# Fewer landing slots in the layers, early loads of expert units in the dense layer, and 2,048-column runs for narrow gate and up

### What is the reference?

```
x: (1, 256, 1024) float32; D_FF = 3584, 8 experts, top 2; two layers
layer 0, 1:  x = x + W_out [ retention | block attention | chunked gMLP ] (rmsnorm(x) @ w_in)     w_in 1024 x 3200
layer 0:     x = x + (silu(h @ w_gate) * (h @ w_up)) @ w_down            h = rmsnorm(x), dense
layer 1:     for e in range(8):
                 x = x + gate[:, e] * (silu(h @ we_gate[e]) * (h @ we_up[e])) @ we_down[e]
result:      rmsnorm(x)
```

### What was edited?

In the layers (the first 78 units) only 4 of the raw slots and 3 of the high buffers are used. The other four raw slots and three high buffers take the first seven units of expert job 0; SyncE issues those loads inside the dense layer, one ahead of every fourth dense unit (`EARLY_AT`). The order of the next places changes with it: masks first, then the slots and buffers of the last layer units as they become free (`ROUTER_SLOTS`). In the narrow jobs, gate and up are now cut in chunks of 2,048, 1,024 and 512 columns: the first has 8 units each of one row block x 2,048 columns (8 KB a row), the second 4 units of 4 KB rows, the third 2 units of 2 KB rows. The down units are as before. Silu, product, transposes and the gather for the next wide job move to the places that fit the new order. The matmuls stay 512 columns wide (256 in the last chunk), and the wide jobs do not change.

```diff
--- before.py
+++ after.py
@@ -38,6 +38,7 @@
 
 UNIT = 2048
 RAW_SLOTS, SPLIT_SLOTS = 8, 6
+LAYER_RAW, LAYER_SPLIT = 4, 3
 IN_CHUNKS = -(-IN_WIDTH // BANK)
 IN_AT_COLUMN = [c * (IN_WIDTH // (8 * IN_CHUNKS)) * 8 for c in range(IN_CHUNKS)] + [IN_WIDTH]
 IN_WIDTHS = [b - a for a, b in zip(IN_AT_COLUMN, IN_AT_COLUMN[1:])]
@@ -108,7 +109,12 @@
 
 
 WIDE = job_units("G0 U0 G1 U1 D0 D1 G2 U2 G3 U3 D2 D3 D4 D5 D6")
-NARROW_JOB = job_units("G0 U0 G1 U1 G2 D0 D1 U2 G3 U3 D2 D3 D4 D5 D6")
+
+
+NARROW_JOB = ([(kind, 0, h) for kind in ("gate", "up") for h in range(8)] + [(kind, 1, h) for kind in ("gate", "up") for h in range(4)]
+              + [("down", c, h) for c in range(4) for h in range(2)] + [(kind, 2, h) for kind in ("gate", "up") for h in range(2)]
+              + [("down", c, h) for c in range(4, FF_CHUNKS) for h in range(2)])
+NARROW_COLUMNS, NARROW_AT = (2 * BANK, BANK, BANK // 2), (0, 2 * BANK, 3 * BANK)
 JOB_UNITS = len(WIDE)
 
 
@@ -122,10 +128,10 @@
 WIDE_TURN_AFTER, WIDE_PARTS_AT = (12, 20, 32, 36), (16, 25, 36, 40)
 WIDE_SLOTS_AFTER, WIDE_SLOTS_AT, NARROW_GATHER_AFTER = 25, 29, 38
 
-NARROW_SILU_AT, NARROW_PRODUCT_AT = (4, 12, 20, 30), (8, 16, 28, 32)
-NARROW_TURN_AFTER, NARROW_COPY_AT = (9, 17, 29, 33), (10, 18, 30, 34)
+NARROW_SILU_AT, NARROW_PRODUCT_AT = (8, 20, 34), (16, 24, 36)
+NARROW_TURN_AFTER, NARROW_COPY_AT = (17, 25, 37), (18, 26, 38)
 NARROW_Y_AT, NARROW_ADD_AT = 0, (6, 11)
-NARROW_SLOTS_AFTER, NARROW_SLOTS_AT, WIDE_GATHER_AFTER = 24, 25, 35
+NARROW_SLOTS_AFTER, NARROW_SLOTS_AT, WIDE_GATHER_AFTER = 27, 27, 39
 WIDE_GATHER_BANKS = (7, 3)
 
 LAYER_UNITS = len(IN_UNITS) + len(OUT_UNITS)
@@ -135,18 +141,22 @@
 MOE_AT = OUT_AT[1] + len(OUT_UNITS)
 
 NORM_TURNED, OUT_TURNED, JOBS_TURNED = (0, 9, 13, 22), (4, 17), 26
-assert JOB_UNITS % SPLIT_SLOTS == 0 and MOE_AT % SPLIT_SLOTS == 0 and DENSE_AT % SPLIT_SLOTS == 0
+assert JOB_UNITS % SPLIT_SLOTS == 0 and DENSE_AT % LAYER_SPLIT == 0
 
 
 
 MASK_SLOTS = [RAW_SLOTS + k for k in range(3)]
 LATE_SLOT, H_SLOT, ROWS_SLOT = (MASK_SLOTS[-1] + k for k in (1, 2, 3))
-SLOT_ORDER = [(MOE_AT + k) % RAW_SLOTS for k in range(RAW_SLOTS)] + MASK_SLOTS + [LATE_SLOT, H_SLOT, ROWS_SLOT]
+LENT = [ROWS_SLOT + 1 + k for k in range(SPLIT_SLOTS)]
+EARLIER_SLOTS = [n % LAYER_RAW for n in range(MOE_AT)]
+OUT_RAW = EARLIER_SLOTS[-len(OUT_UNITS):]
+OUT_SPLIT = [LENT[n % LAYER_SPLIT] for n in range(MOE_AT - LAYER_SPLIT, MOE_AT)]
+EARLY_SLOTS = list(range(LAYER_RAW, RAW_SLOTS)) + LENT[LAYER_SPLIT:]
+EARLY_AT = [2 + 4 * k for k in range(len(EARLY_SLOTS))]
+ROUTER_SLOTS = MASK_SLOTS + OUT_RAW[:2] + OUT_SPLIT[:1] + [LATE_SLOT, OUT_RAW[2], OUT_SPLIT[1], OUT_RAW[3], OUT_SPLIT[2], H_SLOT, ROWS_SLOT]
+SLOT_ORDER = [s for s in EARLY_SLOTS + ROUTER_SLOTS if s not in LENT]
 JOB_SLOTS = 3 * SLOT_ORDER
-LENT = [ROWS_SLOT + 1 + k for k in range(SPLIT_SLOTS)]
-FIRST_SLOTS = (SLOT_ORDER[:-2] + LENT + SLOT_ORDER[-2:] + SLOT_ORDER + LENT + SLOT_ORDER + LENT[:2] + 2 * SLOT_ORDER)
-FIRST_LOADS = len(SLOT_ORDER) + len(LENT)
-EARLIER_SLOTS = [n % RAW_SLOTS for n in range(MOE_AT)]
+FIRST_SLOTS = EARLY_SLOTS + ROUTER_SLOTS + SLOT_ORDER + LENT + SLOT_ORDER + LENT[:2] + 2 * SLOT_ORDER
 assert len(JOB_SLOTS) == len(WIDE) == len(NARROW_JOB) == len(FFN) and len(FIRST_SLOTS) == 2 * JOB_UNITS
 ALL_SLOTS = EARLIER_SLOTS + FIRST_SLOTS
 
@@ -316,6 +326,10 @@
         def slot(t, s, n):
             return t[:, s * UNIT:s * UNIT + n]
 
+        def high_slot(s):
+
+            return s % LAYER_SPLIT if s < MOE_AT else (s - MOE_AT) % SPLIT_SLOTS
+
         def slot_of(s, job=None):
 
             if job is None:
@@ -351,7 +365,7 @@
         def weight_parts(s, k, lo=0, n=BANK, width=BANK, job=None):
 
             a = k * width + lo
-            hi = (s % SPLIT_SLOTS) * UNIT + a
+            hi = high_slot(s) * UNIT + a
             return w_hi[:, hi:hi + n], low_place(s, job)[:, a:a + n]
 
         def turned_block(b, parts):
@@ -397,16 +411,29 @@
 
         def narrow_columns(m):
 
-            return BANK if m < WIDTH_UNITS else BANK // 2
+            return NARROW_COLUMNS[m]
 
         def narrow_product(m):
 
-            return gate_s[:, (m % 2) * BANK:(m % 2) * BANK + narrow_columns(m)]
+            at = BANK if m == 2 else 0
+            return gate_s[:, at:at + narrow_columns(m)]
+
+        def narrow_sums(m, up):
+
+            at = (2 * up + m // 2) * BANK
+            return ps_all[:, at:at + narrow_columns(m)]
+
+        def narrow_turned_at(m):
+
+            at = (6 + m // 2) * BANK
+            return ps_all[:, at:at + narrow_columns(m)]
 
         def narrow_block(c, kk):
 
-            at = kk * P + (c % 2) * NARROW if c // 2 < WIDTH_UNITS else (kk % 2) * P + (kk // 2) * NARROW
-            return narrow_act[:, (c // 2) * BANK + at:(c // 2) * BANK + at + NARROW]
+            m, b = (0, 4 * c + kk) if c < 4 else (1, 4 * (c - 4) + kk) if c < 6 else (2, kk)
+            half = narrow_columns(m) // P
+            at = NARROW_AT[m] + (b % half) * P + (b // half) * NARROW
+            return narrow_act[:, at:at + NARROW]
 
         def wide_done(passes):
 
@@ -427,8 +454,8 @@
 
                     distance = earlier[:s][::-1].index(earlier[s]) + 1
                     sp.wait_ge(unit_used, n - distance + 1)
-                elif earlier[s] in LENT:
-                    sp.wait_ge(unit_used, MOE_AT - SPLIT_SLOTS + LENT.index(earlier[s]) + 1)
+                elif earlier[s] in OUT_SPLIT:
+                    sp.wait_ge(unit_used, MOE_AT - LAYER_SPLIT + OUT_SPLIT.index(earlier[s]) + 1)
                 elif earlier[s] == RAW_SLOTS:
                     sp.wait_ge(att_out, 2 * HEADS)
                     sp.wait_ge(ret_decayed, 2 * HEADS)
@@ -469,19 +496,31 @@
 
             def load_dense(n0, gate, up, down):
                 for i, (kind, c, h) in enumerate(FFN):
+                    if i in EARLY_AT:
+                        load_first(EARLY_AT.index(i))
                     if kind == "down":
                         load(n0 + i, n0 + i, UNIT, 2, rows_of(down, (4 * c + 2 * h) * P, 2, 0, D_MODEL))
                     else:
                         load(n0 + i, n0 + i, UNIT, 4, rows_of(gate if kind == "gate" else up, h * 4 * P, 4, c * BANK, BANK))
 
-            def job_source(unit, gate, up, down):
+            def job_source(unit, gate, up, down, narrow=False):
 
                 kind, m, h = unit
                 parts = unit_parts(unit)
+                if narrow and kind != "down":
+                    cols = 2 * NARROW_COLUMNS[m]
+                    parts = UNIT // cols
+                    return parts, rows_of(gate if kind == "gate" else up, h * parts * P, parts, 2 * NARROW_AT[m], cols)
                 if kind == "down":
                     r0 = (4 * m + 2 * h) * P
                     return parts, down[r0:r0 + 2 * P, :].rearrange("(p k) n -> p k n", k=2)
                 return parts, rows_of(gate if kind == "gate" else up, h * parts * P, parts, m * 2 * BANK, UNIT // parts)
+
+            first = [ins[w][0] for w in ("l1_we_gate", "l1_we_up", "l1_we_down")]
+
+            def load_first(i):
+
+                load(MOE_AT + i, MOE_AT + i, UNIT, *job_source(NARROW_JOB[i], *first, narrow=True))
 
             sp.dma_start(x_res[:, 0, :], x_d[0:P, :]).then_inc(x_landed[0], 16)
             load_mixer_in(0)
@@ -490,9 +529,8 @@
             load_mixer_in(1)
             load_mixer_out(1)
 
-            first = [ins[w][0] for w in ("l1_we_gate", "l1_we_up", "l1_we_down")]
-            for i in range(JOB_UNITS):
-                load(MOE_AT + i, MOE_AT + i, UNIT, *job_source(NARROW_JOB[i], *first))
+            for i in range(len(EARLY_SLOTS), JOB_UNITS):
+                load_first(i)
 
             def expert_weights(job):
 
@@ -508,14 +546,14 @@
                 for i in range(JOB_UNITS):
                     place, landed, _ = raw_place(MOE_AT + i, job)
                     sp.wait_ge(unit_used, n0 + (i - len(SLOT_ORDER) + 1))
-                    parts, src = job_source(units[i], *weights)
+                    parts, src = job_source(units[i], *weights, narrow=units is NARROW_JOB)
                     sp.dma_start(place.rearrange("p (k n) -> p k n", k=parts), src).then_inc(landed, 16)
 
             sp.wait_ge(jobs_ready, 1)
             second = expert_weights(1)
             for i in range(JOB_UNITS):
                 n = MOE_AT + JOB_UNITS + i
-                load(n, n, UNIT, *job_source(NARROW_JOB[i], *second))
+                load(n, n, UNIT, *job_source(NARROW_JOB[i], *second, narrow=True))
             n_pairs = sp.value_load(jobs_i[0:1, N_PAIRS_AT:N_PAIRS_AT + 1], min_val=FIRST_PAIRS, max_val=MAX_PAIRS)
             with sp.Fori(1, n_pairs) as pair:
                 load_job(2 * pair, 2 * JOB_UNITS * pair + MOE_AT, WIDE)
@@ -562,11 +600,11 @@
                 cols = unit_columns(s)
                 place, landed, count = raw_place(s, job)
                 act.wait_ge(landed, count)
-                if used is None and s >= SPLIT_SLOTS:
-                    used = s - SPLIT_SLOTS + 1
```

(85 more changed lines are left out.)

### What did one profiled run look like?

How to read it: one execution, slowest core, us unless ns; L and a number is a source line. 1 busy time by engine, 2 the same in 40 slices (tenths; PEclk the granted TensorE clock), 3 DMA queues, 4 the chain that set the end, 5 groups by cost and what they waited for, 6 DMA issues and landing times.

```text
span 1358.6 us, 16158 instructions
## 1 busy us (share of the span) xinstructions
PE 1273.3 (94%) x6437; PEld 874.0 (64%) x6437; DVE 653.0 (48%) x602; ACT 515.2 (38%) x447; POOL 21.9 (2%) x25
## 2 busy tenths in 40 slices
PE   5999999999999978998789999979999998999996
PEld 5987788888878963432348885337887345888332
DVE  4566644444466663000039991109984115986101
ACT  4364443333354441000038760018763005865001
POOL 0000000000000030000000000000000000000000
PEclk9999999999999989999999999998999998999999
DMA  9743465555455369999999999999999999999995
GB/s 360 239 154 128 155 206 190 192 189 189 141 189 183 121 248 413 408 411 413 406 413 413 404 416 409 407 416 409 409 414 409 412 411 409 412 408 412 410 401 223
DMA packets 123173, 439.92 MB, mean 324 GB/s; under 512 B 7136, under 2 KB 21472, under 8 KB 108512
## 3 DMA queue, kind: packets, MB, share of 16 engines
q1 hardware_dynamic: 122096, 435.75, 83.1%
q10 hardware_dynamic: 1008, 3.15, 0.6%
HBM read 437.82 MB, written 1.05 MB: 323 GB/s over the span
## 4 chain that ended last, share of the span: by engine, by line
PE 79%; DMA 13%; SPq 3%; DVE 3%; ACT 2%; issue 1%; POOL 0%; POOLq 0%; ACTq 0%; DVEq 0%
PE ps_all L1289 19%; PE ps_all L1291 19%; PE ps_all L1290 19%; PE ps_all L1644 16%; DMA raw<-in_l_we_gate 6%; DMA rows_sb<-in_l_we_down 2%; DMA late<-in_l_we_up 2%; SPq L512 2%; DMA masks<-in_l_we_up 1%; DMA raw<-in_l_we_up 1%; DVE raw_lo L819 1%; PE ps_all L1562 1%; SPq L443 1%; PE ps_all L1683 1%; DVE rows_sb L830 1%
## 5 line engine op out<-in xcount | busy, mean ns | idle before, releaser
L819 DVE TENSOR_TENSOR raw_lo<-raw,lent_lo 128x2048 fp32r<-128x2048 f32 (+2 forms) x150 | 332.7, 2244 | 168.5 <-ACT lent_lo L569 168.5
L569 ACT ACTIVATE lent_lo<-raw 128x2048 fp32r<-128x2048 f32 (+2 forms) x150 | 276.0, 1876 | 59.6 <-DMA raw<-in_l_we_gate 44.6
L1289 PE MATMUL ps_all<-raw_lo,h_all 128*128 128x512 f32 (+2 forms) x512 | 199.4, 389 | 9.7 <-DVE h_all L835 5.0
L1291 PE MATMUL ps_all<-lent_lo,h_all 128*128 128x512 f32 (+2 forms) x512 | 196.6, 384 | 0.0
L1290 PE MATMUL ps_all<-lent_lo,h_all 128*128 128x512 f32 (+2 forms) x512 | 196.4, 384 | 0.0
L1644 PE MATMUL ps_all<-raw,narrow_rows 128*64 128x512 f32 (+1 forms) x784 | 149.0, 526 | 9.2 <-DMA raw<-in_l_we_up 4.4
L1290 PE MATMUL ps_all<-lent_lo,job_lo 128*128 128x512 f32 x336 | 133.3, 397 | 0.0
L1291 PE MATMUL ps_all<-lent_lo,narrow_rows_lo 128*128 128x512 f32 x336 | 133.3, 397 | 0.0
L1289 PEld LDWEIGHTS ps_all<-raw_lo,h_all 128*128 128x128 f32 x512 | 97.2, 190 | 28.5 <-DVE h_all L835 6.2
L1644 PEld LDWEIGHTS ps_all<-raw,narrow_rows 128*64 128x64 f32 x784 | 53.9, 137 | 95.8 <-issue 70.8
L717 ACT ACTIVATE narrow_act<-ps_all 128x512 f32<-128x512 f32 (+1 forms) x20 | 10.9, 544 | 256.0 <-PE ps_all L1620 256.0
(11 more groups left out here) (270 smaller groups left out, 1495.9 us busy)
## 6 DMA issues: line engine op xcount, KB each, us to landing
raw<-in_l_we_gate SPq DMA_DIRECT2D x68, 1024.0 KB, 18.7
raw<-in_l_we_up SPq DMA_DIRECT2D x62, 1024.0 KB, 16.9
raw<-in_l_we_down SPq DMA_DIRECT2D x54, 1024.0 KB, 17.2
masks<-in_l_we_gate SPq DMA_DIRECT2D x30, 1024.0 KB, 18.4
masks<-in_l_we_down SPq DMA_DIRECT2D x29, 1024.0 KB, 19.4
raw<-in_l_w_in SPq DMA_DIRECT2D x24, 912.0 KB, 5.1
raw<-in_l_w_gate SPq DMA_DIRECT2D x14, 1024.0 KB, 5.1
raw<-in_l_w_up SPq DMA_DIRECT2D x14, 1024.0 KB, 5.2
```

Of the source, the lines that this page charges most:

```text
L569: nc.scalar.activation(slot(w_hi, s % SPLIT_SLOTS, cols), place[:, 0:cols], ACT.Copy).then_inc(hi_ready, 1)
L819: v.tensor_tensor(low_place(s, job)[:, 0:cols], raw_place(s, job)[0][:, 0:cols], slot(w_hi, s % SPLIT_SLOTS, cols), ALU.subtract).then_inc ...
L1289: mm(dst, a_hi, b_lo, start=start, stop=False)
L1291: return mm(dst, a_hi, b_hi, start=False, stop=stop)
```

### How long did it take before?

| what | value |
| --- | --- |
| time, median of 3 runs | 1359.92 us (1358.83 to 1360.51) |
| the profiled execution | 1360.43 us, its span 1358.6 us |
| TensorE (PE) busy | 1273.3 us, 94% |
| VectorE (DVE) busy | 653.0 us, 48% |
| ScalarE (ACT) busy | 515.2 us, 38% |
| DMA | 439.92 MB, mean 324 GB/s |

### Did it help?

Change in run time: -0.63%.

The changed kernel takes 1351.0 us (median of 4 runs, 1349.29 to 1353.43) against 1360.22 us before, in the same round of runs: a ratio of 0.9937, 95% interval 0.9924 to 0.9950, so about 8.6 us faster (9.2 between the two medians). A second set of 5 runs gave 1351.73 us against 1359.68 us, a ratio of 0.9942 (0.9929 to 0.9956).

What follows compares the result with a forecast made beforehand. TensorE was taken to bound the layers and the DMA the rest; -11.5 (units landed earlier) + 2 (restart) - 4.7 (longer runs) + 2 (layers) = -12 us, so 1347.5 us, range 1341 to 1355.

Steps and rivals of the forecast that it cites:

- What bounds the kernel: TensorE in the layers; behind them the DMA, 410 GB/s at share 1.02 from 518 to 1338 us.
- Not 18 us of seven units, for 20 places are all there are: By 518 us all 20 places have landed instead of about 15.5: 4.5 units, 11.5 us saved.
- The places run full, and restarting the DMA costs about 2 us: Around the first reuse at 518 us, the DMA idles with all places full; restarting it costs an estimated 2 us.
- Runs of 8 KB save 4.7 us: In narrow jobs 3, 5, 7 and 1, 64 units in longer runs save 0.07 us each, 4.7 us.
- 2 us lost in the layers: Four landing slots and three high buffers suffice for dense units; 2 us lost in all, allowed for the mixers.

Runs made afterwards that it cites:

- second trace: The changed kernel itself, unaltered, run again beside three other variants on the same chip: 1351.73 us, trace span 1349.3 us.
- first trace: The changed kernel as first measured against the kernel before: 1351.0 us, trace span 1351.6 us.

### Why was the prediction right in its direction and range, and off in three terms?

The forecast was 1347.5 us, 12 us faster; the kernel came out at 1351.0 us, 8.6 us faster by the ratio and 9.2 by the medians, inside the range of 1341 to 1355. The main cause of what was measured: before the change the DMA, which sets the end from 495 us on, stood nearly idle between 470 and 495 us (share 0.31), and about 5 of the 20 places had not been filled when the first expert unit was used. With seven places taken from the layers and a new order of places it runs there (share 0.81, or 1.01 where no expert load was issued before the last layer load), and all 20 are filled. With the new places and their order alone, and the narrow jobs as before, the kernel took 1354.6 us, 5.1 us less. The longer runs of the narrow jobs alone took it to 1356.3 us, 3.4 us less.

Whether the seven places or the new order fill the DMA is open. The idle DMA was not only short of free places: the three mask places were free by about 470 us (the changed kernel loads them at 470.23 and 468.91 us in its two traces), but the old order asked for them only at 495.34 us, behind raw slots that were still in use, and for all six high buffers after that. Three units are 7.7 us of DMA time (3 x 2.56), an estimate of what loading the masks first could have brought without taking any slot from the layers. No run has the new order with the old 8 slots and 6 buffers.

**What bounds the kernel: right.** Before, the DMA moved 410 GB/s at share 1.02 from 518 to 1338 us, and the time follows the bytes still to come when the first expert unit is used.

**"Not 18 us of seven units, for 20 places are all there are": right.** By 518 us the changed kernel's mean is 206 GB/s against 196, 5.2 MB or 5 units more, 12.7 us of DMA time where 11.5 were forecast. That the early hour is not what counts was shown by issuing no expert load in the dense layer at all: 1350.5 us, the same time.

**"The places run full, and restarting the DMA costs about 2 us": the step that failed.** The prediction priced the restart alone. The full places cost 6.5 to 7.7 us: from 518 to 560 us the DMA moves 332 and 344 GB/s in two traces against 407 before. The restart itself, from the issue of the first load of the second lap to 525 us, is 1.8 and 2.0 us of that, as estimated. Two things were put at nothing. One is the wait until the first unit has been used, 1.7 and 1.0 us behind 518 us, with all 20 places taken. The other, 4.2 and 3.4 us between 525 and 560 us, is for the most part the order of the places in the second lap. The queue of loads waits strictly in order. Behind the four raw slots of units 0 to 3 it asks for the mask place of unit 7, while the lent buffers of units 4 to 6, which come free sooner, are asked for only as the 38th to 40th load. Hence the gap of several us in the queue up to 533.6 us. With the second lap in the order of the first, a change of one line, the DMA is full from 525 us on and the kernel took 1347.4 us, 4.3 us less. With the old slots in the layers such a gap costs nothing: with the new narrow jobs alone the queue stood from 538.8 to 551.8 us and the DMA's share of 518 to 560 us was 1.02, because its loads had been issued well ahead of its work.

**"Runs of 8 KB save 4.7 us": about right as a rate, but not all of it arrived.** Job 1's first units, 8 KB a row, now move at 423 GB/s, where the same job's gate units moved 409 GB/s in 4 KB rows. The row is that of the changed kernel's second trace:

```profile
600.00:615.00 15.00, 15.00 (x70) 5.06 (x66) 1.22 (x1) 1.02 (x1) 0.00 (x0) 1.00 1.02 423
```

From 560 to 1320 us the changed kernel moved 413 GB/s in both traces against 410 before, 5.6 us over 760 us; rates rounded to 1 GB/s leave that open by 2 us, and 4.7 lies inside. With the new narrow jobs alone the kernel gained 3.4 us, and its end carries 1.3 us more than before (9.6 us against 8.3 from the fall of the DMA's rate to the last unit's end): together 4.7. On a rate that grows with the run the Trainium skill's page "DMA: Bandwidth & Descriptors", section "Why small descriptors are slow (HBM only)", states a fixed overhead of about 3 bus cycles of 32 bytes for each packet. By it an estimate is 3/131 of the time at 4 KB and 3/259 at 8 KB, 1.1% between them. The traces have 2.9 to 3.4%: the direction agrees, the size is larger, and the measurement decides.

**A step that was missing: the end.** The new order puts the last gate and up units later, and with them the gather for the next job, behind unit 39 of 42 instead of 35. In the last job its 2.85 us stand between the last units, and TensorE has no time left to catch up: the last unit ends 10.4 to 10.6 us after the DMA's rate falls, not 8.3. With the chunk and the gather four units sooner it was 8.6 us, and the kernel took 1348.4 us, about 3 us less; some 2 of them are the end's.

**"2 us lost in the layers": too much.** TensorE began its last layer matmul at 494.4 us before the change and at 494.8 and 493.5 us in the two traces after it: no loss beyond what two executions differ by. Four landing slots and three high buffers are enough.

The sum as measured, in the order units, full places, runs, end: -12.7 + 7.7 - 4.7 + 2.1 = -7.6 us for the first trace, whose span is 7.0 us shorter than before, and -12.7 + 6.5 - 4.7 + 2.3 = -8.6 us for the second, whose span is 9.3 us shorter. What the layers and the clock do to the first use is already inside the second term. The terms come from rounded rates and are good to about 1 us each, and that of the runs is the forecast's.

### What carries over to other kernels?

- Where the DMA sets the end, ask when it is idle, and whether a place is lacking or only asked for too late; a prefetch gains only up to the places there are. Count them all, and expect the DMA to stop at the moment when all are full.
- A ring whose loads wait in order should take its places again in the order in which they come free. While the DMA has a backlog a wrong order costs nothing; once a prefetch has removed the backlog, it shows at once (here 4.3 us).
- Work that is moved later in a repeated job must also be looked at in the last repetition, where nothing behind it gives TensorE time to catch up.

### What was not expected of the hardware?

The DMA does not stop at full rate. Its last 4 us and more run at half of it, before the change

```profile
1338.00:1342.00 4.00, 3.37 (x18) 0.89 (x15) 0.00 (x0) 0.00 (x0) 0.00 (x0) 1.00 0.49 207
```

and after it (1326 to 1330 us of the second trace: share 0.53, 221 GB/s), so the last unit lands about 6 us after the fall (before the change TensorE waits for it up to 1343.87 us, and the fall is at 1337.5). All loads had been issued long before (in the kernel before the change the last one by 1319.4 us, 18 us ahead of the fall); what halves the rate was not traced.

The clock's return at the start of job 0 is not the same in each execution. After TensorE had been busy for 11 to 13 of the 23 us from 495 to 518 us, with a granted clock of 0.55 to 0.70 in that stretch (0.50, which it was in 505 to 515 us before the change, is 1.2 GHz, and 1.00 is 2.4 GHz), it stood at 1.00 in 518 to 525 us before the change and at 0.67 and 0.79 in the two traces after it. The load that waits for the use of the first unit went out at 518.26, 520.38 and 519.00 us. That the clock has just these two levels is also what the Trainium skill's page "TensorE: Matmul & The Clock Gate", section "What's actually happening", states, and the stretches that lie wholly in one state agree, at 0.50 and 1.00. With full places the DMA waits as well: from 518 to 520.38 us it moved 117 GB/s.
